# Feed-forward of a decoder trunk: 512-column prompt products and separate fp32 sample rows in place of three 344-column tiles

## The chip, the cores and the metric

One core of one Trainium2 chip runs the whole program. The metric is the device time of one execution in microseconds (us); the runs below are three executions of the kernel before, and the profile is one further execution.

## The reference, cut to what matters

`D_MODEL` is 1024, there are 1024 prompt tokens and 8 sample tokens (one each of 8 sequences), `D_FF` is 4096, all float32. The part that the change touches is the last step of the layer, computed for both token groups with the same weights but with their own modulation (shift, scale, gate):

```python
h = rmsnorm(x, norm2_g[l]) * (1 + sc2) + sh2
x = x + g2 * (jnp.square(jax.nn.relu(h @ w_ff1[l])) @ w_ff2[l])
```

After it comes one more `rmsnorm`, whose result is stored.

## The kernel before, in words

Activations lie transposed: `xT` holds, for each of 8 blocks of 128 features, a row of N = 1032 columns (1024 prompt tokens, then the 8 sample tokens). A matmul therefore takes a 128x128 piece of a weight as the stationary operand and columns of tokens as the moving one. To keep float32 accuracy at fp32r speed, weight and activation are each split in two: ScalarE (ACT) rounds a raw weight tile `wraw` to `whi` (`high`, L526 to L532), GpSimd (POOL) subtracts and leaves the rest in `wlo` (`low`, L451 to L456); activations are `hhi`/`hlo` after the norm and `hid_hi`/`hid_lo` after the squared ReLU. A product is the sum of three: `whi*hi + whi*lo + wlo*hi`. The 1032 columns are taken as NT = 3 tiles of TW = 344, each into its own PSUM bank of an accumulator pair `acc[2][3]` (`product`, L1225 to L1236):

```python
for w, x in ((whi, hi), (whi, lo), (wlo, hi)):
    for t in range(NT):
        nc.tensor.matmul(out[:, t, 0:TW], w[:, slot, b, :], x[:, k, t * TW:(t + 1) * TW], ...)
```

The feed-forward walks over 64 weight units of 512 KB, numbered from `U_FF`: in 8 groups, four units of `w_ff1` (`up`, L1477: 8 blocks, so 72 matmuls a unit) and, one group later, four units of `w_ff2` (`down`, L1492: two output chunks of 4 blocks, 72 matmuls a unit). `wraw`, `whi` and `wlo` have two slots each. SyncE (SP) loads unit u once `wlo` of u-2 is done (`load_ff`, L380); ACT makes `whi` of u once TensorE (PE) has finished the product that used its slot. The first two up units are interleaved (`products_of_two`, L1238), since their activations come block by block. Results of `up` are squared by ACT and VectorE (DVE) (`hidden`, L664 and L1102), those of `down` are added to `xT` by DVE (`residual`, L943, and `residual_sample` for the 8 sample columns). The last four down units (L1555 to L1574, `part`) go tile by tile, so that the final norm and the stores can follow each tile. GpSimd normalises the 8 sample columns (`sample_h`, L466) before PE starts on the feed-forward (L1502). The groups run in hardware loops on every engine (PE's at L1512). Earlier in the program `modulate_cols` (L1337) and `modulate` (L1360) multiply 9 condition rows, padded to 32, by raw float32 weights: the weights are the moving operand, and the array is used as four column tiles of 32 (`tile_position`).

Of the kernel before, what the change touches and what calls it, by code (L numbers as in the profile page):

```python
# [105 lines left out]
LAG = 2  # L106
SQ = {2: 0, 3: CONV_C, 4: CONV_C + KD}
# [3 lines left out]
def decoder_trunk(nc, x_prompt, x_sample, c_prompt, c_sample, state_pool, state_sconv, state_conf,  # L111
# [11 lines left out]
    with ctx:  # L123
# [11 lines left out]
        vecT = sb("vecT", [P, 84])  # L135
        tapT = sb("tapT", [P, CK * CONV_C])
        cT = sb("cT", [P, KD, 32])
        A1 = sb("A1", [P, KD, R])
        A2 = sb("A2", [P, KD, R])
        pw = sb("pw", [P, POOL_C, P])  # L140
        past_pool = sb("past_pool", [P, POOL_C, S])
        past_sconv = sb("past_sconv", [P, CONV_C, S])
        past_conf = sb("past_conf", [P, CONV_C, S])
        head_rc = sb("head_rc", [P, POOL_C, PAD])
        gate_s = sb("gate_s", [P, KD, S])
        hs = sb("hs", [P, KD, S])
        sample_sq = sb("sample_sq", [P, S])
        small = sb("small", [P, KD, S])
        last_cols = sb("last_cols", [P, 2, P])
        states_out = sb("states_out", [P, 2, P])  # L150
        sumsq = sb("sumsq", [P, R])
        rstd = sb("rstd", [P, R])

# [96 lines left out]
        xs_updated = sem("xs_updated")  # L250
        rows_full = sem("rows_full")
# [13 lines left out]
        def flat(ap):  # L265

            return ap[:, :, 0:TW]

# [57 lines left out]
        def _(sp):  # L326
# [53 lines left out]
            def load_ff(u, slot, src, k):  # L380
                sp.wait_ge(wlo_ready, u - 1)
                sp.dma_start(wraw[:, slot, :].rearrange("p (k n) -> p k n", k=k), src
                             ).then_inc(w_loaded[slot], 16)

            def load_up(u0, f0):
                for j in range(FG):
                    load_ff(u0 + j, (U_FF + j) % 2, w1v[:, :, bass.ds((f0 + j) * P, P)], KD)

            def load_down(u0, f0):
                for j in range(FG):  # L390
                    load_ff(u0 + j, (U_FF + j) % 2, w2v[:, bass.ds(f0, FG), j * 256:(j + 1) * 256], FG)

            load_up(U_FF, 0)
            with sp.Fori(0, NG - 1) as g:
                load_up(U_FF + 4 + g * 8, g * FG + FG)
                load_down(U_FF + 8 + g * 8, g * FG)
# [18 lines left out]
        def _(pool):  # L415
# [15 lines left out]
            const(nc.gpsimd.memset(sumsq[:], 1.0))  # L431
            for w in work:
                const(nc.gpsimd.memset(w[:, 0:PAD], 0.0))
# [32 lines left out]
            def sample_h(A, shift, k0, k1):  # L466

                n = k1 - k0
                xs = xT[:, k0:k1, T:N]
                h = hs[:, k0:k1, :]  # L470
# [3 lines left out]
                link(nc.gpsimd.tensor_tensor(h, h, modT[:, shift + k0:shift + k1, 1:R], ALU.add))  # L474
# [7 lines left out]
            for k in range(KD):  # L482
                if k == LAG:
                    low(1, 1, 8)
                pool.wait_ge(gains_ready, k + 1)
                sample_h(A1, 0, k, k + 1)
# [4 lines left out]
            sample_h(A2, 3 * KD, 0, KD)  # L491
            with pool.Fori(U_FF + 2, U_END - FG, 2) as u:
                low(u, U_FF % 2, 8)
                low(u + 1, (U_FF + 1) % 2, 8)
# [7 lines left out]
        def _(act):  # L502
# [161 lines left out]
            def hidden(at, slot, j):  # L664
                act.wait_ge(psum_full, C_FF + at + 1)
                act.wait_ge(freed_v, V_FF + at)
                nc.scalar.activation(tiled(wk[0]), flat(acc[:, (C_FF + j) % 2, :, :]), ACT.Relu  # L667
                                     ).then_inc(relu_ready, 1)
                act.wait_ge(freed_v, V_FF + at + 1)
                nc.scalar.activation(hid_hi[:, slot + j, :], wk[1 + j % 2][:], ACT.Copy  # L670
                                     ).then_inc(hid_hi_ready, 1)

            def high_ff(j0, pairs, last):

                u = U_FF + j0 + 2
                high(u, u % 2, 8, u // 2 + 1 + pairs, C_FF + last)

            for j in range(FG):
                high_ff(j, 0, j)
                hidden(j, 0, j)  # L680

            def step(g, slot, highs=FG):

                for j in range(FG):
                    high_ff(4 + j, g * 4, g * 12 + 4 + j)
                    hidden(g * 12 + 4 + j, slot, j)
                for j in range(highs):
                    high_ff(8 + j, g * 4, g * 12 + 9 + 2 * j)

            with act.Fori(0, NG - 2, 2) as g:  # L690
                step(g, FG)
                step(g + 1, 0)
            step(NG - 2, FG, 2)
            act.wait_ge(psum_full, C_FF + AT_LAST - KD)
            for u in range(U_END - FG, U_END):
                act.wait_ge(w_loaded[u % 2], 16 * (u // 2 + 1))
                nc.scalar.activation(split_at(whi, u), wraw[:, u % 2, :].rearrange("p (k n) -> p k n", n=P),
                                     ACT.Copy).then_inc(whi_ready, 1)

# [26 lines left out]
        def _(dve):  # L726
# [375 lines left out]
            def hidden(at, f, slot, j):  # L1102
                dve.wait_ge(psum_full, C_FF + at + 1)
                dve.wait_ge(relu_ready, f + 1)
                q = wk[1 + j % 2]
                nc.vector.scalar_tensor_tensor(tiled(q), flat(acc[:, (C_FF + j) % 2, :, :]), 0.0, tiled(wk[0]),  # L1106
# [3 lines left out]
                nc.vector.tensor_tensor(hid_lo[:, slot + j, :], q[:], hid_hi[:, slot + j, :].bitcast(F32),  # L1110
                                        ALU.subtract).then_inc(hid_lo_ready, 1)

            def down(at, updated):

                for d in range(KD):
                    dve.wait_ge(psum_full, C_FF + at + d + 1)
                    if d == 0:
                        dve.wait_ge(x_updated, updated)
                    residual(C_FF + d, d, 5 * KD)
                residual_sample(5 * KD, V_FF + at + KD, updated + 2)  # L1120

            for j in range(FG):
                hidden(j, j, 0, j)

            def step(g, slot):
                for j in range(FG):
                    hidden(g * 12 + 4 + j, g * FG + FG + j, slot, j)
                down(g * 12 + 8, g * 2 + 4)

            with dve.Fori(0, NG - 2, 2) as g:  # L1130
                step(g, FG)
                step(g + 1, 0)
            step(NG - 2, FG)

# [42 lines left out]
            for t in range(NT):  # L1177
                for d in range(KD):
                    if d >= 2:
                        add_part(t, d - 1)  # L1180
                    part(t * KD + d, last_bank(t * KD + d), 5 * KD)
                    if t and d == 1:
                        mean_of_tile(t - 1)
# [12 lines left out]
        def _(pe):  # L1196
# [28 lines left out]
            def product(out, slot, blocks, hi, lo, ready=None):  # L1225


                for i, (b, k) in enumerate(blocks):
                    if ready:
                        ready(k)  # L1230
                    for w, x in ((whi, hi), (whi, lo), (wlo, hi)):
                        for t in range(NT):
                            last = nc.tensor.matmul(out[:, t, 0:TW], w[:, slot, b, :], x[:, k, t * TW:(t + 1) * TW],  # L1233
# [4 lines left out]
            def products_of_two(u0, outs, nth, ahead=0, before=None):  # L1238


                for step in range(KD + LAG + ahead):
                    if before:
                        before(step)
                    for j in range(2):
# [5 lines left out]
                        for w, x in ((whi, hhi), (wlo, hhi), (whi, hlo)):  # L1250
                            if j == 0 and w is whi:
                                pe.wait_ge(hhi_ready if x is hhi else hlo_ready, nth * KD + k + 1)
                            for t in range(NT):
                                last = nc.tensor.matmul(outs[j][:, t, 0:TW], w[:, (u0 + j) % 2, k, :],  # L1254
                                                        x[:, k, t * TW:(t + 1) * TW],
# [141 lines left out]
            for u in range(U_FF):  # L1397
# [10 lines left out]
                if u == 0:  # L1408
# [4 lines left out]
                    products_of_two(0, [chunk_of(n), chunk_of(n + 1)], 0, COLS_AHEAD, cols_and_sample)  # L1413
# [63 lines left out]
            def up(at, j0, pairs, first=0):  # L1477

                for j in range(first, FG):
                    pe.wait_ge(wlo_ready, U_FF + j0 + j + 1 + pairs * 2)  # L1480
                    freed_before(at + j)
                    product(acc[:, (C_FF + j) % 2, :, :], (U_FF + j) % 2, [(b, b) for b in range(KD)], hhi, hlo
                            ).then_inc(psum_full, 1)

            def freed_before(at):

                if isinstance(at, int) and at < 2:
# [4 lines left out]
            def down(at, j0, pairs, f, slot):  # L1492
                pe.wait_ge(hid_lo_ready, f)
                for j in range(FG):
                    pe.wait_ge(wlo_ready, U_FF + j0 + j + 1 + pairs * 2)
                    for dd in range(2):
                        d = 2 * j + dd
                        freed_before(at + d)
                        product(acc[:, (C_FF + d) % 2, :, :], (U_FF + j) % 2,
                                [(2 * b + dd, slot + b) for b in range(FG)], hid_hi, hid_lo).then_inc(psum_full, 1)  # L1500
# [7 lines left out]
            def step(g, slot):  # L1508
                up(g * 12 + 4, 4, g * 4)
                down(g * 12 + 8, 8, g * 4, g * FG + FG, FG - slot)  # L1510

            with pe.Fori(0, NG - 2, 2) as g:  # L1512
                step(g, FG)
                step(g + 1, 0)
            step(NG - 2, FG)
# [12 lines left out]
            def tile_sums(t):  # L1528

                pe.wait_ge(ms_ready, 3 + t)  # L1530
                for d in (0, KD - 1):
# [24 lines left out]
            for t in range(NT):  # L1556
                for d in range(KD):
                    i, u = t * KD + d, U_END - FG + d // 2
                    if t == 0:
                        pe.wait_ge(wlo_ready, u + 1)  # L1560

# [43 lines left out]
```

## Time and profile before

| | |
|---|---|
| runs of the kernel before | 1146.77, 1147.46, 1150.07 us; median 1147.46 us |
| profiled execution | span 1144.4 us from its first to its last instruction; its own time stands nowhere on the page; the median lies 3.1 us above the span |
| busy in the span | PE 97%, its weight loads (PEld) 94%, DVE 46%, ACT 21%, POOL 22% |
| chain that ended last | PE 83%, DVE 12% |
| mean granted TensorE clock | 0.983 of full speed |

PE is TensorE's matmuls, PEld its weight loads, which run beside them. A matmul's record reaches from its start to the end of its drain, so records of one stream overlap: the pace of a stream is the distance of the starts, not the mean duration. A float32 (not fp32r) matmul of the source leaves two records, one for each of its two passes. SPq is the queue in which SyncE issues transfers.

### The profile page before, as it was taken

How to read it: one execution, taken by the hardware profiler on the slowest of the kernel's cores; microseconds unless marked ns; L12 is line 12 of the kernel's file. 1: busy time of each engine (PE TensorE's matmuls, PEld its weight loads, DVE VectorE, ACT ScalarE, POOL GpSimd, SP SyncE). 2: the span in 40 equal slices, each digit the busy share in tenths (PEclk: the TensorE clock that was granted, in tenths of full speed). 3: DMA queues.
4: the chain of work that ended last, by engine and by line, in shares of the span. 5: the costliest groups of instructions: out<-in, count | busy, mean ns of one | idle time of the engine just before them, and what ended most of it. 6: DMA issues, size and time to landing. Idle time of an engine off the chain costs nothing.

```text
span 1144.4 us, 16468 instructions
## 1 busy us (share of the span) xinstructions
PE 1105.7 (97%) x7055; PEld 1075.7 (94%) x7055; DVE 531.5 (46%) x670; ACT 244.6 (21%) x269; POOL 255.7 (22%) x190
## 2 busy tenths in 40 slices
PE   6899999996999999999999999999999999999996
PEld 5688889996999899999999999999999999999996
DVE  5897699999566742132222133222222223222355
ACT  6321121110233432211210211220221120122111
POOL 2731122121122212222221222121212121212200
PEclk8899999998999899999999999999999999999999
DMA  9978211110111111111111111111111111111212
GB/s 282 321 287 313 54 38 40 53 35 13 47 46 54 35 38 56 38 56 37 56 38 57 38 56 37 56 37 57 38 56 38 56 38 56 38 56 38 74 50 99
DMA packets 97172, 83.15 MB, mean 73 GB/s; under 512 B 2663, under 2 KB 92718, under 8 KB 95039
## 3 DMA queue, kind: packets, MB, share of 16 engines
q1 hardware_dynamic: 96350, 80.87, 22.7%
q8 instruction: 59, 0.97, 0.3%
q10 hardware_dynamic: 417, 0.65, 0.2%
q0 software_dynamic: 336, 0.58, 0.2%
q14 instruction: 10, 0.08, 0.0%
HBM read 77.77 MB, written 4.81 MB: 72 GB/s over the span
## 4 chain that ended last, share of the span: by engine, by line
PE 83%; DVE 12%; issue 1%; DMA 1%; SPq 1%; ACT 1%; POOL 0%; DVEq 0%; POOLq 0%; ACTq 0%
PE acc L1233 70%; DVE dc L892 7%; PE acc L1254 4%; PE modps L1367 1%; DMA ada<-in_w_ada 1%; PE acc L1524 1%; PE acc L1522 1%; PE acc L1523 1%; PE modps L1345 1%; DVE work L1020 1%; DVE work L911 1%; PE tps L1265 1%; PE acc L1551 1%; DVE work L1174 1%; PE acc L1294 1%
## 5 line engine op out<-in xcount | busy, mean ns | idle before, releaser
L456 POOL TENSOR_TENSOR wlo<-wraw,whi 128x1024 fp32r<-128x1024 f32 (+2 forms) x89 | 210.3, 2363 | 794.8 <-ACT whi L531 794.8
L531 ACT ACTIVATE whi<-wraw 128x1024 fp32r<-128x1024 f32 (+2 forms) x89 | 90.9, 1021 | 673.7 <-PE acc L1233 635.6
L1233 PE MATMUL acc<-hhi,whi 128*128 128x344 f32 x1080 | 230.3, 322 | 2.4 <-issue 1.7
L1233 PE MATMUL acc<-hlo,whi 128*128 128x344 f32 x1080 | 228.9, 320 | 0.0
L1233 PE MATMUL acc<-hhi,wlo 128*128 128x344 f32 x1080 | 228.0, 319 | 0.0
L1233 PEld LDWEIGHTS acc<-hhi,whi 128*128 128x128 f32 x1080 | 181.2, 188 | 7.3 <-issue 7.1
L1233 PEld LDWEIGHTS acc<-hlo,whi 128*128 128x128 f32 x1080 | 182.6, 189 | 0.0
L1233 PEld LDWEIGHTS acc<-hhi,wlo 128*128 128x128 f32 x1080 | 180.1, 188 | 0.0
L948 DVE SCALAR_TENSOR_TENSOR xT<-acc,modT,xT 128x688 f32<-128x688 f32 x72 | 67.2, 933 | 226.7 <-PE acc L1233 226.0
L1106 DVE SCALAR_TENSOR_TENSOR work<-acc,work 128x1032 f32<-128x1032 f32 x32 | 39.4, 1232 | 249.8 <-ACT work L667 249.8
L1233 PE MATMUL acc<-hid_hi,whi 128*128 128x344 f32 x672 | 142.2, 320 | 0.0
L1233 PE MATMUL acc<-hid_lo,whi 128*128 128x344 f32 x672 | 142.0, 319 | 0.0
L1233 PE MATMUL acc<-hid_hi,wlo 128*128 128x344 f32 x672 | 141.9, 319 | 0.0
L892 DVE SCALAR_TENSOR_TENSOR dc<-glu,tapT,dc 128x1023 f32<-128x1023 f32 (+14 forms) x90 | 134.5, 1495 | 2.9
L1233 PEld LDWEIGHTS acc<-hid_lo,whi 128*128 128x128 f32 x672 | 113.0, 188 | 0.0
L1233 PEld LDWEIGHTS acc<-hid_hi,whi 128*128 128x128 f32 x672 | 112.5, 188 | 0.0
L1233 PEld LDWEIGHTS acc<-hid_hi,wlo 128*128 128x128 f32 x672 | 112.4, 188 | 0.0
L1110 DVE TENSOR_TENSOR hid_lo<-work,hid_hi 128x1032 fp32r<-128x1032 f32 x32 | 39.5, 1233 | 39.1 <-ACT hid_hi L670 39.1
L670 ACT ACTIVATE hid_hi<-work 128x1032 fp32r<-128x1032 f32 x32 | 34.1, 1067 | 42.1 <-DVE work L1106 42.1
L950 DVE SCALAR_TENSOR_TENSOR xT<-acc,modT,xT 128x336 f32<-128x336 f32 x72 | 40.2, 558 | 0.0
L1233 PE MATMUL acc<-yab_hi,whi 128*128 128x344 f32 x120 | 27.2, 337 | 9.5 <-DVE yab_lo L1029 8.9
L667 ACT ACTIVATE work<-acc 128x1032 f32<-128x1032 f32 x32 | 32.5, 1015 | 0.0
(181 smaller groups left out, 982.2 us busy)
## 6 DMA issues: line engine op xcount, KB each, us to landing
wraw<-in_w_ff SPq DMA_DIRECT2D x64, 512.0 KB, 3.9
ada<-in_w_ada SPq DMA_DIRECT2D x16, 1024.0 KB, 8.2
wraw<-in_w_in SPq DMA_DIRECT2D x17, 512.0 KB, 4.7
ada<-in_w_ada SPq DMA_DIRECT2D x16, 512.0 KB, 7.4
xrow<-in_x_prompt SPq DMA_DIRECT2D x8, 512.0 KB, 8.6
out<-work SPq DMA_DIRECT2D x6, 512.0 KB
wraw<-in_w_out SPq DMA_DIRECT2D x8, 320.0 KB, 3.2
wraw<-in_w_out SPq DMA_DIRECT2D x4, 384.0 KB, 3.2
```

The costliest lines, as they stand in the source:

```text
L456: nc.gpsimd.tensor_tensor(o, a, b, ALU.subtract).then_inc(wlo_ready, 1)
L531: nc.scalar.activation(whi[:, slot, 0:n, :].rearrange("p k n -> p (k n)"), wraw[:, slot, 0:n * P], ACT.Copy).then_inc(whi_ready, 1)
L667: nc.scalar.activation(tiled(wk[0]), flat(acc[:, (C_FF + j) % 2, :, :]), ACT.Relu).then_inc(relu_ready, 1)
L670: nc.scalar.activation(hid_hi[:, slot + j, :], wk[1 + j % 2][:], ACT.Copy).then_inc(hid_hi_ready, 1)
L892: ins = nc.vector.scalar_tensor_tensor(dc[:, c, s:T], glu[:, c, 0:T - s], tapT[:, tap:tap + 1], dc[:, c, s:T], ALU.mult, ALU.add)
L911: link(nc.vector.tensor_tensor(dst[lo:P, PAD:PAD + T], src[lo:P, PAD:PAD + T], src[lo:P, PAD - w:PAD - w + T], ALU.add))
L948: nc.vector.scalar_tensor_tensor(pair(xT[:, d, 0:2 * TW]), ps[:, 0:2, 0:TW], g1, pair(xT[:, d, 0:2 * TW]), ALU.mult, ALU.add)
L950: nc.vector.scalar_tensor_tensor(xT[:, d, 2 * TW:T], ps[:, 2, 0:w2], g1, xT[:, d, 2 * TW:T], ALU.mult, ALU.add)
L1106: nc.vector.scalar_tensor_tensor(tiled(q), flat(acc[:, (C_FF + j) % 2, :, :]), 0.0, tiled(wk[0]), ALU.max, ALU.mult).then_inc(freed_v, 1)
L1110: nc.vector.tensor_tensor(hid_lo[:, slot + j, :], q[:], hid_hi[:, slot + j, :].bitcast(F32), ALU.subtract).then_inc(hid_lo_ready, 1)
L1233: last = nc.tensor.matmul(out[:, t, 0:TW], w[:, slot, b, :], x[:, k, t * TW:(t + 1) * TW], start=(i == 0 and w is whi and x is hi), stop=( ...
L1254: last = nc.tensor.matmul(outs[j][:, t, 0:TW], w[:, (u0 + j) % 2, k, :], x[:, k, t * TW:(t + 1) * TW], start=(k == 0 and w is whi and x is ...
```

## The change

For all 32 up units and the first 28 down units the three tiles of 344 become two of 512 that hold prompt tokens alone (`TILES_FF`; the last four down units keep theirs). The 8 sample tokens go through the feed-forward as rows, in plain float32 over `wraw`, with the weights as the moving operand and four column tiles of 32. For each pair of up units `sample_up` (16 matmuls of 128 columns) is followed, one product later, by a copy of the rows on ACT (`sample_rows`), two transposes on PE (`sample_turn`) and a short sum and square on DVE (`hidden_sample`); for each pair of down units `sample_down` does 8 matmuls of 256 columns into the third banks, which accumulate over the groups. At the end ACT copies that sum (L713 and L737 of the new file), PE transposes it (8 transposes) and DVE adds it to `xT` (`sample_sum`). The loads of units now also wait until the pair's sample rows have been computed, and the loops are written out.

```diff
+TILES_FF = ((0, HALF), (HALF, HALF))
...
             def load_ff(u, src, k):
                 sp.wait_ge(wlo_ready, u - 1)
+                if U_FF <= u - 2 < U_END - FG:
+                    sp.wait_ge(smp_done, batch_of(u - 2) + 1)
...
+            def sample_up(n, u):
+                raw_pair(u)
+                if n:
+                    pe.wait_ge(srow_ready, n)
+                for k in range(KD):
+                    q = k % 4
+                    for j in range(2):
+                        last = nc.tensor.matmul(modps[32 * q:32 * q + 32, j * P:(j + 1) * P], hs[:, k, :],
+                                                wraw[:, (u + j) % 2, k * P:(k + 1) * P],
...
+                                                tile_position=(0, 32 * q), skip_group_check=True)
+            def sample_turn(n):
+                pe.wait_ge(srow_ready, n + 1)
+                if n:
+                    pe.wait_ge(hid_s_ready, n)
+                for j in range(2):
+                    last = nc.tensor.transpose(tps[:, j * P:(j + 1) * P], srow[:, j * P:(j + 1) * P], ident[:])
+            def sample_down(g, u, j):
+                raw_pair(u)
+                pe.wait_ge(hid_s_ready, 2 * g + 2)
+                for i in range(2):
+                    for b in range(FG):
+                        last = nc.tensor.matmul(acc[32 * b:32 * b + 32, j // 2, 2, i * 256:(i + 1) * 256],
+                                                hid_s[:, g * FG + b, :], wraw[:, (u + i) % 2, b * 256:(b + 1) * 256],
...
+            def up(g, u0, at, first=0):
+                for j in range(first, FG):
+                    if j % 2 == 0:
+                        sample_up(2 * g + j // 2, u0 + j)
+                    pe.wait_ge(wlo_ready, u0 + j + 1)
+                    freed_before(at + j)
+                    product(ff_bank(j), (u0 + j) % 2, [(b, b) for b in range(KD)], hhi, hlo, tiles=TILES_FF
                             ).then_inc(psum_full, 1)
+                    if j % 2 == 0:
+                        sample_turn(2 * g + j // 2)
...
-            pe.wait_ge(h_sample_ready, KD + 1)
+            def first_sample(step):
+                if step == 5:
+                    pe.wait_ge(h_sample_ready, KD + 1)
+                    sample_up(0, U_FF)
...
-            products_of_two(U_FF, [chunk_of(C_FF), chunk_of(C_FF + 1)], 1)
-            up(0, 0, 0, 2)
+            products_of_two(U_FF, [chunk_of(C_FF), chunk_of(C_FF + 1)], 1, TILES_FF, 0, first_sample)
+            sample_turn(0)
+            up(0, U_FF, 0, 2)
```

The first place is PE's order at the end of the two interleaved up units. In the kernel before (a row names the output, then the moving and the stationary operand or the reverse):

```order
L1254 MATMUL acc<-hhi,wlo 128x344 x3
L1254 MATMUL acc<-hlo,whi 128x344 x3
L1233 MATMUL acc<-hhi,whi 128x344 [waits freed_v,wlo_ready]
L1233 MATMUL acc<-hhi,whi 128x344 x2
L1233 MATMUL acc<-hlo,whi 128x344 x3
L1233 MATMUL acc<-hhi,wlo 128x344 x3
```

The same place in the change (`modps` and `tps` are the two spare PSUM banks, `hs` the normalised sample columns, `srow` the copied rows):

```order
L1329 MATMUL acc<-hlo,whi 128x512 x2
L1583 MATMUL tps<-ident,srow 128x128 [waits srow_ready]
L1583 MATMUL tps<-ident,srow 128x128
L1571 MATMUL modps<-wraw,hs 32x128 [waits srow_ready,w_loaded0,w_loaded1]
L1571 MATMUL modps<-wraw,hs 32x128 x15
L1308 MATMUL acc<-hhi,whi 128x512 [waits freed_v,wlo_ready]
L1308 MATMUL acc<-hhi,whi 128x512
L1308 MATMUL acc<-hlo,whi 128x512 x2
L1308 MATMUL acc<-hhi,wlo 128x512 x2
```

Threes of 344 columns have become twos of 512, and two transposes and 16 sample matmuls stand between the products. The second place is PE's seam from an up unit to a down unit, in the kernel before:

```order
L1233 MATMUL acc<-hhi,wlo 128x344 x3
L1493 REGISTER_ALU
L1495 REGISTER_ALU [waits hid_lo_ready]
L1490 REGISTER_ALU [waits wlo_ready]
L1233 MATMUL acc<-hid_hi,whi 128x344 [waits freed_v]
L1233 MATMUL acc<-hid_hi,whi 128x344 x2
L1233 MATMUL acc<-hid_lo,whi 128x344 x3
```

and in the change (`hid_s`: the squared sample columns):

```order
L1308 MATMUL acc<-hhi,wlo 128x512 x2
L1592 MATMUL acc<-wraw,hid_s 32x256 [waits hid_s_ready,w_loaded0,w_loaded1]
L1592 MATMUL acc<-wraw,hid_s 32x256 x7
L1308 MATMUL acc<-hid_hi,whi 128x512 [waits freed_v,hid_lo_ready,wlo_ready]
L1308 MATMUL acc<-hid_hi,whi 128x512
L1308 MATMUL acc<-hid_lo,whi 128x512 x2
```

Eight sample matmuls of 256 columns have come in ahead of the down product, and the register work of the loop has gone.

## Rows read from the trace of the kernel before

**Rows 1.** The page: engines, and the chain that ended last by line.

```profile
PE 1105.7 (97%) x7055; PEld 1075.7 (94%) x7055; DVE 531.5 (46%) x670; ACT 244.6 (21%) x269; POOL 255.7 (22%) x190
...
PE acc L1233 70%; DVE dc L892 7%; PE acc L1254 4%; PE modps L1367 1%; DMA ada<-in_w_ada 1%; PE acc L1524 1%; PE acc L1522 1%; PE acc L1523 1%; PE modps L1345 1%; DVE work L1020 1%; DVE work L911 1%; PE tps L1265 1%; PE acc L1551 1%; DVE work L1174 1%; PE acc L1294 1%
```

**Rows 2.** Chain in order of time, feed-forward: start us, us, what.

```profile
391.72 1.33 POOL hlo L476
393.10 22.96 PE acc L1254 x144
416.06 204.30 PE acc L1233 x1296
620.36 0.75 issue
621.11 181.86 PE acc L1233 x1152
802.97 0.92 issue
803.89 272.66 PE acc L1233 x1728
```

**Rows 3.** Busy time by stretch (columns: us, then engines, clock, DMA).

```profile
393.10:1076.20 683.10, 681.43 (x4319) 680.87 (x4320) 188.91 (x253) 135.85 (x132) 149.01 (x62) 1.00 0.16 48
```

**Rows 4.** PE's timeline, fp32r stream at the low clock (start us, us, what).

```profile
279.50 1.06 PE L1233 MATMUL acc<-yab_lo,whi 128*128 128x344 f32 x3
280.36 1.06 PE L1233 MATMUL acc<-yab_hi,wlo 128*128 128x344 f32 x3
281.22 1.06 PE L1233 MATMUL acc<-yab_hi,whi 128*128 128x344 f32 x3
```

**Rows 5.** PE by stretch: us, busy (records), granted clock, DMA.

```profile
278.60:282.00 3.40, 3.40 (x12) 0.50 0.00 0
...
385.30:386.50 1.20, 1.20 (x5) 1.00 0.00 0
```

**Rows 6.** PE's timeline, a float32 product of 344 columns, six passes.

```profile
385.10 1.90 PE L1294 MATMUL acc<-work,ones 128*128 128x344 f32 x6
```

**Rows 7.** Durations of one record by line, ns: min/median/max.

```profile
L1294 PE MATMUL acc<-work,ones x18: 452/452/942, 25.3 to 386.5; 128*128 128x344 f32 x18
L1345 PE MATMUL modps<-ada,cT x128: 379/384/636, 23.4 to 54.7; 128*32 128x256 f32 x128
L1367 PE MATMUL modps<-ada,cT x128: 592/592/617, 69.9 to 130.4; 128*32 128x512 f32 x128
L1233 PE MATMUL acc<-hhi,whi x1080: 315/320/582, 73.5 to 1029.9; 128*128 128x344 f32 x180
```

**Rows 8.** PE's timeline, the last fp32r matmuls before a 9 us pause.

```profile
268.94 0.64 PE L1233 MATMUL acc<-yab_hi,wlo 128*128 128x344 f32 x3
278.48 0.94 PE L1233 MATMUL acc<-yab_hi,whi 128*128 128x344 f32 x2 [8.90 <-DVE yab_lo L1029]
```

**Rows 9.** PE's timeline, eight 256-column float32 matmuls in column tiles.

```profile
41.74 1.07 PE L1345 MATMUL modps<-ada,cT 128*32 128x256 f32 x16
42.74 0.74 PE L1254 MATMUL acc<-hhi,whi 128*128 128x344 f32 x3
43.32 0.63 PE L1254 MATMUL acc<-hhi,wlo 128*128 128x344 f32 x3
```

**Rows 10.** PE's timeline, from the fp32r stream into column tiles, transposes and back.

```profile
99.11 0.64 PE L1233 MATMUL acc<-hlo,whi 128*128 128x344 f32 x3
99.59 0.64 PE L1233 MATMUL acc<-hhi,wlo 128*128 128x344 f32 x3
100.16 2.78 PE L1367 MATMUL modps<-ada,cT 128*32 128x512 f32 x24
102.87 0.66 PE L1377 MATMUL tps<-ident,work 128*128 128x128 f32 x4
103.28 0.72 PE L1233 MATMUL acc<-hhi,whi 128*128 128x344 f32 x3
```

**Rows 11.** Start of the feed-forward on DVE (start us, us, what).

```profile
390.26 1.28 DVE L821 SCALAR_TENSOR_TENSOR hlo<-work,modT,hhi 128x1024 fp32r<-128x1024 f32 x1
...
392.79 1.34 DVE L821 SCALAR_TENSOR_TENSOR hlo<-work,modT,hhi 128x1024 fp32r<-128x1024 f32 x1
```

**Rows 12.** The page: making a weight unit ready, and its load.

```profile
L456 POOL TENSOR_TENSOR wlo<-wraw,whi 128x1024 fp32r<-128x1024 f32 (+2 forms) x89 | 210.3, 2363 | 794.8 <-ACT whi L531 794.8
L531 ACT ACTIVATE whi<-wraw 128x1024 fp32r<-128x1024 f32 (+2 forms) x89 | 90.9, 1021 | 673.7 <-PE acc L1233 635.6
...
wraw<-in_w_ff SPq DMA_DIRECT2D x64, 512.0 KB, 3.9
```

More of the change, by code:

```diff
@@ L106 @@
 LAG = 2
+HALF = 512
+TILES_ALL = tuple((t * TW, TW) for t in range(NT))
+TILES_FF = ((0, HALF), (HALF, HALF))
 SQ = {2: 0, 3: CONV_C, 4: CONV_C + KD}
@@ L267, in flat, with halves, ff_bank, batch_of @@
             return ap[:, :, 0:TW]
+        def halves(ap):
+            return ap[:, 0:2, :].rearrange("p t w -> p (t w)")
+        def ff_bank(c):
+            return acc[:, (C_FF + c) % 2, :, :]
+        def batch_of(u):
+            return (u - U_FF) // 2
         def tiled(ap):
@@ L490, in _ @@
             pool.wait_ge(gains_ready, KD + 1)
[L491 to L494, printed above, removed]
+            sample_h(A2, 3 * KD, 0, KD, False)
+            pool.wait_ge(new_stored, 16 * (2 * POOL_C + 4 * CONV_C))
+            nc.gpsimd.memset(hid_s[:], 0.0).then_inc(hid_s_zero, 1)
+            for u in range(U_FF + 2, U_END - FG):
+                low(u, u % 2, 8)
             for u in range(U_END - FG, U_END):
@@ L690, in _, with sample_rows, high_ff @@
[L690 to L693, printed above, removed]
+            def sample_rows(n, u):
+                act.wait_ge(smp_done, batch_of(u) + 1)
+                if n:
+                    act.wait_ge(smp_turned, n)
+                nc.scalar.activation(srow[:, 0:2 * P], modps[:, 0:2 * P], ACT.Copy).then_inc(srow_ready, 1)
+            def high_ff(u, last):
+                high(u, u % 2, 8, u // 2 + 1, C_FF + last)
@@ new lines, in up @@
+            def up(g, u0, at):
+                for j in range(FG):
+                    if j % 2 == 0:
+                        sample_rows(2 * g + j // 2, u0 + j)
+                    high_ff(u0 + j + 2, at + j)
+                    hidden(at + j, FG * (g % 2), j)
+            up(0, U_FF, 0)
+            for g in range(NG - 1):
+                up(g + 1, U_FF + 4 + 8 * g, 12 * g + 4)
+                for j in range(FG if g < NG - 2 else 2):
+                    high_ff(U_FF + 10 + 8 * g + j, 12 * g + 9 + 2 * j)
@@ L1115, in down @@
+            def down(at):
                 for d in range(KD):
                     dve.wait_ge(psum_full, C_FF + at + d + 1)
[L1117 to L1133, printed above, removed]
+                    if at == 8 and d == 0:
+                        dve.wait_ge(x_updated, 4)
+                    x = xT[:, d, 0:T]
+                    nc.vector.scalar_tensor_tensor(x, halves(ff_bank(d)), modT[:, 5 * KD + d, 0:1], x,
+                                                   ALU.mult, ALU.add).then_inc(freed_v, 1)
+            up(0, 0)
+            for g in range(NG - 1):
+                up(g + 1, 12 * g + 4)
+                down(12 * g + 8)
@@ L1223, in freed, with product @@
                     pe.wait_ge(v_ready, name[1] + 1)
-            def product(out, slot, blocks, hi, lo, ready=None):
+            def product(out, slot, blocks, hi, lo, ready=None, tiles=TILES_ALL):
                 for i, (b, k) in enumerate(blocks):
@@ L1231, in product @@
                     for w, x in ((whi, hi), (whi, lo), (wlo, hi)):
-                        for t in range(NT):
-                            last = nc.tensor.matmul(out[:, t, 0:TW], w[:, slot, b, :], x[:, k, t * TW:(t + 1) * TW],
+                        for t, (c0, cw) in enumerate(tiles):
+                            last = nc.tensor.matmul(out[:, t, 0:cw], w[:, slot, b, :], x[:, k, c0:c0 + cw],
                                                     start=(i == 0 and w is whi and x is hi),
@@ L1236, in product, with products_of_two @@
                 return last
-            def products_of_two(u0, outs, nth, ahead=0, before=None):
+            def products_of_two(u0, outs, nth, tiles, ahead=0, before=None):
                 for step in range(KD + LAG + ahead):
@@ L1474, in _ @@
             keep_clock(WARM[2])
[L1477 to L1483, printed above, removed]
             def freed_before(at):
-                if isinstance(at, int) and at < 2:
+                if at < 2:
                     freed(C_FF + at - 2)
@@ L1490, in freed_before, with raw_pair @@
                     pe.wait_ge(freed_v, V_FF - 1 + at)
-            def down(at, j0, pairs, f, slot):
-                pe.wait_ge(hid_lo_ready, f)
+            def raw_pair(u):
+                for v in (u, u + 1):
+                    pe.wait_ge(w_loaded[v % 2], 16 * (v // 2 + 1))
+            def sample_up(n, u):
[7 more added lines that the diff above has]
+                                                wraw[:, (u + j) % 2, k * P:(k + 1) * P],
+                                                start=(k < 4 and j == 0), stop=(k >= 4),
+                                                tile_position=(0, 32 * q), skip_group_check=True)
+                last.then_inc(smp_done, 1)
@@ L1494, in down @@
+            def down(g, u0, at):
+                slot = FG * (g % 2)
                 for j in range(FG):
-                    pe.wait_ge(wlo_ready, U_FF + j0 + j + 1 + pairs * 2)
+                    if j % 2 == 0:
+                        sample_down(g, u0 + j, j)
+                    pe.wait_ge(wlo_ready, u0 + j + 1)
+                    pe.wait_ge(hid_lo_ready, g * FG + FG)
                     for dd in range(2):
```

158 lines of the change are left out of this document (106 added, 52 removed).

## The prediction

> **What bounds the kernel now.** I read the page first: PE's matmuls are busy for 97% of the span, and 74% of the chain that ended last is two lines of PE matmuls into `acc`, L1233 and L1254 [rows 1]. Then the chain in order of time: from 393.10 us on, the feed-forward is one unbroken run of PE matmuls, 144 + 1296 + 1152 + 1728 of them, with two breaks of 0.75 and 0.92 us where a hardware loop of PE turns round, and nothing but POOL's last sample instruction ahead of it [rows 2]. The stretch view over exactly the part that the change rewrites, from the first feed-forward matmul to the first tile-wise one, gives the number that everything hangs on: 683.10 us, of which 681.43 us hold 4320 matmuls, at the full granted clock (1.00, that is 2.4 GHz), while DVE is busy 189 us, ACT 136 us and POOL 149 us [rows 3]. So PE alone sets the time there. One 344-column matmul costs 681.43 / 4320 = 157.7 ns, start to start. What the other engines save or get is off the path, and what counts is how long PE takes for the same columns in another form.
>
> **The pace of a 512-column fp32r matmul** is the large term, and no row shows one. So I ask what the 157.7 ns are made of. 344 columns at 2.4 GHz are 143.3 ns, so 14.4 ns are extra. At the low clock (0.50, 1.2 GHz [rows 5]) three of the same matmuls start 0.86 us apart [rows 4], 286.7 ns each, which is 344 / 1.2 with no extra at all. A plain float32 pass, which takes two cycles a column, has starts (1.90 - 0.452) / 5 = 289.6 ns apart [rows 6, 7] at the full clock [rows 5]: 286.7 plus 2.9. So only about 3 ns belong to the hand-over between matmuls; the other 11 appear only where a fresh column is wanted every 0.417 ns. The durations say the same: 452, 379 and 592 ns for float32 passes of 344, 256 and 512 columns are the streaming time (286.7, 213.3, 426.7) plus 165.5 of drain each, but fp32r's 320 ns leave 154.5 for 344 columns, not 143.3 [rows 7]. Nor is it the next weight load that disturbs it: the last three matmuls before a pause of 9 us, when nothing is loaded, last as long (0.64 us for the three [rows 8]) as all the others do [rows 10].
>
> Two readings remain: a slower feed, 154.5 / 344 = 0.449 ns a column, or a fee of 11 ns a matmul. A fee in fixed time would show at the low clock as well, where the three starts leave no room for it, unless it is hidden there. I take the feed. Then 512 columns cost 512 x 0.449 + 3.2 = 233.1 ns. The bounds: 234.7 if all of 157.7 scales, 227.7 with a fixed fee (213.3 + 11.2 + 3.2), and 216.2 (213.3 + 2.9) if the extra vanishes in a longer matmul as it does in float32.
>
> The Trainium skill (TensorE: Matmul & The Clock Gate, Back-to-back issue gap) gives a warm gap of N/2.4 + 2.5 ns. By that 344 columns would take 145.8 ns, and the trace has 157.7, so for fp32r the measurement decides; its estimate for 512 columns is 215.8 ns, with which the sum below would end at 1130 instead of 1180 us.
>
> **The change part by part.**
>
> - Products: 32 up units and 28 down units, 60 x 72 = 4320 matmuls, become 60 x 48 = 2880. 2880 x 233.1 = 671.3 us instead of 681.4: **-10.1 us**. (At 216.2: -58.8; at 227.7: -25.7; at 234.7: -5.5.)
> - `sample_down`: 14 visits of 8 float32 matmuls of 256 columns in four column tiles. L1345 is just this: from its start at 41.74 to the next stream 1.00 us, and the first three matmuls after it take 0.74 instead of 0.63 [rows 9]. Into it: the stream would have gone on at 99.59 + 0.47 = 100.06, the tiles start at 100.16 [rows 10], 0.10 more. 1.21 us a visit, 14 visits: **+16.9**.
> - `sample_up`: 16 visits of 16 matmuls of 128 columns: as many columns, 2048, and twice the instructions. Between 1.21 us (the four tiles work side by side, 0.85 of it streaming) and 3.8 us (32 passes of 107 ns one after another, plus 0.36) a visit. I take 1.21, since in L1345 too the two passes of a matmul follow each other on one tile and the four tiles still overlapped (16 passes of 213 ns in 1.07 us): **+19.4**.
> - `sample_turn`: 16 times two transposes. Four take 103.28 - 102.87 = 0.41 us [rows 10]; two take 0.2, with 0.1 to enter and 0.1 to leave as above: **+6.4**. The eight transposes at the end, likewise: **+1.0**.
> - Loops written out: the breaks of 0.75 and 0.92 us [rows 2] go: **-1.7**.
> - Start: PE no longer waits until 393.10 for POOL's sample columns [rows 2], but DVE delivers the blocks of `hlo` only from 391.54 on and 2.5 us apart [rows 11], so PE waits for the second and third block instead; with 12 x 0.233 = 2.8 us a block it then catches up. **0**, within 1 us.
> - At nothing: the copies on ACT, the sums on DVE and POOL's memset, under engines that are busy a fifth to a quarter of the stretch [rows 3]. DVE's three residual instructions become one. The new wait of the loads: SP now issues units u+2 and u+3 only after the sample visit at the start of product u, and behind it in SP's queue stand only later loads. A load takes 3.9 us and the two splits 1.0 and 2.4 [rows 12], and the split of u+2 has to wait for the end of product u, some 11 us (48 x 0.233), anyway. If that cover went, PE would stand up to 6 us at each pair. `sample_turn` waits for ACT's copy, which was issued a whole product earlier.
>
> Sum: -10.1 + 16.9 + 19.4 + 6.4 + 1.0 - 1.7 = **+32 us**. The durations come from the one profiled execution, whose span is 1144.4 us and whose own time is not on the page; set on the median of the runs, 1147.5, the sum gives **1180 us**, 2.8% slower. The whole trade turns at (681.4 - 42.0) / 2880 = 222 ns a matmul.
>
> **The rivals.**
>
> 1. *The extra vanishes at 512 columns* (the other side: faster). Place: each matmul of the stretch; price 216.2 ns, -58.8 us, so 1147.5 - 58.8 + 42.0 = **1131 us**. It decides below 222 ns. For it: float32 passes, whose streaming time is 287 ns and more, and matmuls at the low clock show no extra [rows 4, 6], so it might be a least duration of some 155 ns that a longer stream covers; the skill's rule above amounts to this. Against it: those streams ask for columns at half the rate, so they cannot tell a slow feed from a least duration, and the float32 transposes of rows 10 follow each other every 0.1 us, so there is no such minimum for matmuls in general.
> 2. *A fixed fee.* 227.7 ns, 1147.5 - 25.7 + 42.0 = **1164 us**. For it: fewer matmuls pay it; against it: rows 4.
> 3. *The sample rows run one tile after the other.* `sample_up` puts two matmuls, four passes, in a row on the same tile, L1345 only one. 16 x (3.8 - 1.2) = 41 us more: **1221 us** with the forecast's pace, 1172 with that of rival 1. Against it: the overlap in rows 9, although passes of one tile are neighbours there as well.
>
> **How the numbers follow.** Slow feed with side-by-side tiles 0.44; rival 1 0.27; rival 2 0.19; rival 3 0.10. The likeliest is the feed, hence 1180 us; its own range, from a partly fixed fee to transitions that cost half as much again, is 1166 to 1197. Since rival 1 holds more than two chances in ten, the range goes down to it and a little past it, for cheaper transitions: 1128. Upwards it stops at 1200, which leaves out rival 3. What a measurement of this kernel can tell from no change is about 0.3%, 3.4 us. Only rival 1 and its mixture with cheap transitions end faster by more than that: 0.28. A stop within 3.4 us needs a pace within 1.2 ns of 222: 0.03. Slower: 0.69.
>
> **What would show it.** In the profile after, the pace of the 512-column stream, read from starts of neighbouring pairs: 0.466 us a pair bears out the feed, 0.455 the fee, 0.432 rival 1, and the duration of one record would be near 395, 390 or 379 ns. L1571 should take about 1.0 us a visit from its start to the product behind it, 3.5 if the tiles queue. PE should show no idle time on SP's loads or ACT's copies in the feed-forward; a row with such a releaser and more than a few us would make the terms set at nothing wrong. The forecast is wrong if the pace is under 222 ns, whatever the rest does.

## The result, and the profile after

The changed kernel takes 1175.97 us (median of four runs, 1175.55 to 1176.51) beside 1147.44 us for the kernel before (1146.77 to 1150.07): 1.0243 times as long, 95% interval 1.0229 to 1.0256, or 28.5 us more. The forecast was 1180 us. The profiled execution took 1175.61 us with a span of 1173.8 us, 29.4 us more than the span before.

The page has the engines' line and the chain by engine (compare [rows 1]):

```profile
PE 1136.0 (97%) x6391; PEld 956.7 (82%) x6391; DVE 512.5 (44%) x581; ACT 250.2 (21%) x288; POOL 254.8 (22%) x190
...
PE 82%; DVE 13%; SPq 2%; issue 1%; DMA 1%; ACT 1%; DVEq 0%; ACTq 0%
```

PE is as full as it was, with 664 records fewer and 30 us more: fewer, longer matmuls, and more time in them. DVE and POOL lose a little, and in the feed-forward PE waits for them only at its start (1.7 us on DVE's `hlo`, shown below).

The stretch view from the first feed-forward matmul to the first tile-wise one (us, then PE, PEld, DVE, ACT, POOL, clock, DMA share and GB/s) answers to [rows 3]:

```profile
392.34:1104.93 712.59, 710.83 (x3651) 560.50 (x3649) 173.11 (x165) 142.67 (x152) 149.78 (x63) 1.00 0.16 47
```

The same stretch was 683.28 us long before (393.10 to 1076.38). The whole loss is here: 29.3 of the 29.4 us. The clock is full in both, and PE is idle for 1.8 us of 712.6 (1.7 of 683.3 before). So the question is only what PE does in it, and the chain in order of time (start us, us, what) shows that [rows 2]:

```profile
398.51 7.69 PE acc L1329 x32
...
419.89 11.35 PE acc L1308 x48
431.46 11.15 PE acc L1308 x48
443.66 11.37 PE acc L1308 x48
...
491.20 22.50 PE acc L1308 x96
514.70 22.48 PE acc L1308 x96
```

The unbroken stream has become pieces. A pair of up products repeats after 443.66 - 419.89 = 23.77 us, a pair of down units after 514.70 - 491.20 = 23.50 us, and both hold 96 matmuls of 512 columns. PE's timeline at one visit of each kind, and at one turn, answers to [rows 9, 10] (start us, us from the first start to the last end, what):

```profile
441.52 0.62 PE L1308 MATMUL acc<-hlo,whi 128*128 128x512 f32 x2
441.98 0.63 PE L1308 MATMUL acc<-hhi,wlo 128*128 128x512 f32 x2
442.54 1.12 PE L1571 MATMUL modps<-wraw,hs 128*32 128x128 f32 x32
443.59 0.74 PE L1308 MATMUL acc<-hhi,whi 128*128 128x512 f32 x2
444.17 0.63 PE L1308 MATMUL acc<-hlo,whi 128*128 128x512 f32 x2
...
454.87 0.38 PE L1583 MATMUL tps<-ident,srow 128*128 128x128 f32 x2
...
513.08 0.62 PE L1308 MATMUL acc<-hid_hi,wlo 128*128 128x512 f32 x2
513.63 1.07 PE L1592 MATMUL acc<-wraw,hid_s 128*32 128x256 f32 x16
514.63 0.74 PE L1308 MATMUL acc<-hid_hi,whi 128*128 128x512 f32 x2
```

Undisturbed pairs start 0.46 to 0.47 us apart, as forecast (0.466). An up visit holds the stream from 442.54 to 443.59, 1.05 us; it begins 0.10 us later than the next pair would have (441.98 + 0.465), and the first pair behind it takes 0.58 instead of 0.465. A down visit is the same with 1.00 us. That is the picture of L1345 before [rows 9], and the forecast had taken its numbers over. The durations of single records (ns, min/median/max) close this part (compare [rows 7]):

```profile
L1308 PE MATMUL acc<-hid_hi,wlo x448: 387/394/404, 492.2 to 1104.7; 128*128 128x512 f32 x150
```

394 ns where the slow feed asked for 395, the fixed fee for 390 and the rival for 379.

### The profile page after: what moved, and what is told of

It reads as the page before. It is cut to its first block, busy times and chain, and to the rows that moved or that the text cites. A ratio compares the mean times of both kernels' runs of the same rounds, so it can differ in the third digit from the quotient of the medians.

```text
span 1173.8 us, 14625 instructions
## 1 busy us (share of the span) xinstructions
PE 1136.0 (97%) x6391; PEld 956.7 (82%) x6391; DVE 512.5 (44%) x581; ACT 250.2 (21%) x288; POOL 254.8 (22%) x190
## 4 chain that ended last, share of the span: by engine, by line
PE 82%; DVE 13%; SPq 2%; issue 1%; DMA 1%; ACT 1%; DVEq 0%; ACTq 0%
PE acc L1308 67%; DVE dc L940 7%; PE acc L1329 3%; PE modps L1571 1%; PE modps L1442 1%; SPq L371 1%; PE acc L1592 1%; PE acc L1644 1%; PE acc L1642 1%; PE acc L1643 1%; DVE work L1068 1%; DVE work L959 1%; PE tps L1340 1%; DMA ada<-in_w_ada 1%; PE acc L1672 1%
## 5 line engine op out<-in xcount | busy, mean ns | idle before, releaser
L1308 PE MATMUL acc<-hhi,whi 128*128 128x512 f32 (+1 forms) x840 | 230.5, 367 | 0.8 <-ACT work L656 0.6
L1308 PE MATMUL acc<-hlo,whi 128*128 128x512 f32 (+1 forms) x840 | 227.0, 363 | 0.0
L1308 PE MATMUL acc<-hhi,wlo 128*128 128x512 f32 (+1 forms) x840 | 226.5, 362 | 0.0
L1188 DVE SCALAR_TENSOR_TENSOR xT<-acc,modT,xT 128x1024 f32<-128x1024 f32 x56 | 71.9, 1284 | 226.1 <-PE acc L1308 226.1
L1154 DVE SCALAR_TENSOR_TENSOR work<-acc,work 128x1024 f32<-128x1024 f32 x32 | 39.2, 1224 | 274.0 <-ACT work L703 274.0
L1308 PE MATMUL acc<-hid_hi,whi 128*128 128x512 f32 x448 | 141.9, 398 | 0.0
L1308 PE MATMUL acc<-hid_hi,wlo 128*128 128x512 f32 x448 | 140.6, 395 | 0.0
L1308 PE MATMUL acc<-hid_lo,whi 128*128 128x512 f32 x448 | 140.5, 395 | 0.0
L1158 DVE TENSOR_TENSOR hid_lo<-work,hid_hi 128x1024 fp32r<-128x1024 f32 x32 | 39.2, 1225 | 38.7 <-ACT hid_hi L705 38.7
L705 ACT ACTIVATE hid_hi<-work 128x1024 fp32r<-128x1024 f32 x32 | 34.0, 1061 | 45.0 <-DVE work L1154 45.0
```

The source lines that it names most:

```text
L705: nc.scalar.activation(hid_hi[:, slot + j, 0:T], wk[1 + j % 2][:, 0:T], ACT.Copy).then_inc(hid_hi_ready, 1)
L1154: nc.vector.scalar_tensor_tensor(q, halves(ff_bank(j)), 0.0, wk[0][:, 0:T], ALU.max, ALU.mult).then_inc(freed_v, 1)
L1158: nc.vector.tensor_tensor(hid_lo[:, slot + j, 0:T], q, hid_hi[:, slot + j, 0:T].bitcast(F32), ALU.subtract).then_inc(hid_lo_ready, 1)
L1188: nc.vector.scalar_tensor_tensor(x, halves(ff_bank(d)), modT[:, 5 * KD + d, 0:1], x, ALU.mult, ALU.add).then_inc(freed_v, 1)
L1308: last = nc.tensor.matmul(out[:, t, 0:cw], w[:, slot, b, :], x[:, k, c0:c0 + cw], start=(i == 0 and w is whi and x is hi), stop=(i == len( ...
```

## The experiments

**1. What a matmul costs by width and type.** 222 matmuls into the spare bank, ahead of the feed-forward of the kernel before:

```diff
             keep_clock(WARM[2])
...
+            for i in range(24):
+                nc.tensor.matmul(modps[:, 0:512], (y0, y1)[i % 2][:, 0:P], y0[:, 0:512], start=True, stop=True)
...
+            bf = ones[:].bitcast(mybir.dt.bfloat16)
+            for i in range(24):
+                nc.tensor.matmul(modps[:, 0:256], bf[:, 0:P], bf[:, 0:256], start=True, stop=True)
```

> The kernel before with 222 matmuls into the spare bank ahead of the feed-forward, in streams of one width and type: 344, 512 (two weights in turn), 512 (one weight), 256 in fp32r, then 256, 512, 344 columns in bf16, then 344 and 128 in fp32r. Slow feed of four-byte operands (0.449 ns a column and about 3 ns): starts 233 ns apart at 512, 118 at 256, 61 at 128, 157.7 at 344, the same with one weight; bf16 at 2.4 GHz with the same 3 ns: 216, 146 and 110 ns. Rival, the extra belongs to the load of a fresh weight: 512 columns with one weight fall to 216 ns, and bf16 keeps an extra of 11 ns (227, 157, 121). Rival, a fixed fee of 11 ns a matmul: 121 at 256 and 68 at 128.

PE's timeline has one row for each stream:

```profile
391.64 4.86 PE L1478 MATMUL modps<-yc_hi 128*128 128x344 f32 x30
396.34 5.68 PE L1480 MATMUL modps<-yc_hi 128*128 128x512 f32 x24
401.86 5.64 PE L1482 MATMUL modps<-yc_hi 128*128 128x512 f32 x24
407.34 2.98 PE L1484 MATMUL modps<-yc_hi 128*128 128x256 f32 x24
410.17 2.79 PE L1486 MATMUL modps<-ones 128*128 128x256 bf16 x24
412.80 5.34 PE L1488 MATMUL modps<-ones 128*128 128x512 bf16 x24
417.98 3.66 PE L1491 MATMUL modps<-ones 128*128 128x344 bf16 x24
421.36 4.05 PE L1494 MATMUL modps<-yc_hi 128*128 128x344 f32 x24
425.24 2.79 PE L1496 MATMUL modps<-yc_hi 128*128 128x128 f32 x24
427.87 0.69 PE L1254 MATMUL acc<-hhi,whi 128*128 128x344 f32 x3
```

From the start of one stream to the start of the next, divided by the matmuls of the stream, fp32r takes 230 ns at 512 columns (5.52 / 24), 228 with one weight, 118 at 256 and 156.7 at 344 (4.70 / 30); bf16 takes 110 at 256 and 215.8 at 512. The seam of two streams makes this uncertain by some 0.1 us, 4 ns a matmul. Inside a stream there is no seam: a row's length less its last record, over the 23 distances in between, gives 117.4 ns for fp32r at 256 columns ((2.98 - 0.28) / 23), 230 at 512, and for bf16 109.4, 145.7 (344 columns, last record 0.308 us) and 215.7. So fp32r is slower than bf16 by some 8, 11 and 14 ns at 256, 344 and 512 columns. The extra goes with the four-byte operands and it grows with the width, which speaks against a fixed fee (121 ns at 256 columns). At 512 columns alone this experiment would not decide it: 230 lies between the feed's 233 and the fee's 228, and why this stream is 2.5 ns faster than that of the feed-forward (next experiment) was not tried.

The stream with one weight throughout shows that a change of weight costs nothing to speak of. It does not take the weight load away: each of its 24 matmuls has one, of 188 ns, and in bf16 the loads are short too (98 ns). Whether the load of a four-byte weight slows the matmul that it runs beside is answered by the changed kernel. PEld's timeline at the down visit shown above:

```profile
513.63 0.59 PEld L1592 LDWEIGHTS acc<-wraw,hid_s 128*32 128x32 f32 x16 [0.36 <-issue]
```

PEld is idle for 0.36 us ahead of the visit, so the last product matmul there streams with no load beside it. Yet none of the 448 records of its kind above is shorter than 387 ns, where bf16 takes 379 at this width. As far as the ends of records can be trusted, it is the moving columns and not the loads that carry the extra.

The Trainium skill (TensorE: Matmul & The Clock Gate, Back-to-back issue gap) gives N/2.4 + 2.5 ns as the warm gap of isolated matmuls: the bf16 stream agrees (215.8), fp32r does not. One stream missed the expectation: 128 columns of fp32r take 110 ns, not 61. Below some width something else sets the pace; what it is was not tried, and no fp32r product of the feed-forward is that narrow.

**2. The products without the sample rows.**

```diff
             def up(g, u0, at, first=0):
                 for j in range(first, FG):
-                    if j % 2 == 0:
-                        sample_up(2 * g + j // 2, u0 + j)
...
-                    if j % 2 == 0:
-                        sample_turn(2 * g + j // 2)
...
-                    if j % 2 == 0:
-                        sample_down(g, u0 + j, j)
```

> The changed kernel without sample_up, sample_turn and sample_down and what waits for them, so the eight sample tokens go without their feed-forward; the 512-column products, the written-out loops and the transposes at the end stay. If the loss is the sample visits and the products give 10 to 12 us as forecast: 1147.4 - 12 - 1.7 + 1 = 1135 us, and the difference to the changed kernel, some 41 us, is the price of the 30 visits and 16 turns. Rival, the visits are cheap and the loss sits in waits of the new order (loads, hidden sums, start): over 1150 us.

1134.8 us, 0.9879 of the kernel before (0.9852 to 0.9906). Its chain has one piece where the changed kernel has dozens:

```profile
400.74 18.87 PE acc L1322 x80
419.61 647.44 PE acc L1301 x2784
```

647.28 us from the first of the 2784 matmuls to the first tile-wise one at 1066.89 are 232.5 ns each. From its own first matmul at 394.57 the stretch is 672.3 us long: 11.0 less than before, 40.3 less than with the sample rows. This splits the result: the wide products and the written-out loops earn 11 us, the sample rows cost 40.

**3. The order of the sample matmuls.**

```diff
-                for k in range(KD):
-                    q = k % 4
-                    for j in range(2):
+                for j in range(2):
+                    for k in range(KD):
+                        q = k % 4
```

> The changed kernel with the loops of sample_up exchanged, so that neighbouring matmuls always go to different column tiles. Tiles work side by side whatever the order (forecast): 1176 us within 1.5 us, and 1.05 us from the first to the last record of a visit. Rival, two matmuls in a row on one tile hold each other up: 16 visits lose 0.3 us or more each, 1171 us or less.

1173.71 us (1172.69 to 1174.77), between the two. The trace decides:

```profile
441.63 1.08 PE L1571 MATMUL modps<-wraw,hs 128*32 128x128 f32 x32
...
465.37 1.08 PE L1571 MATMUL modps<-wraw,hs 128*32 128x128 f32 x32
```

A visit takes 1.08 us from its first start to its last end instead of 1.12, and a pair 23.74 instead of 23.79 us: 16 x 0.05 = 0.8 us, not the 5 of the rival. Two matmuls in a row on one tile hold each other up by next to nothing. Of the 1.6 us between the two profiled spans (1173.8 and 1172.2) the other half lies ahead of the feed-forward, which starts at 391.50 instead of 392.34 us (last section).

**4. The loops alone.**

```diff
-            with pe.Fori(0, NG - 2, 2) as g:
+            for g in range(0, NG - 2, 2):
                 step(g, FG)
                 step(g + 1, 0)
```

> The kernel before with TensorE's loop over the feed-forward groups written out and nothing else changed. Forecast: the two breaks of 0.75 and 0.92 us go, 1147.4 - 1.7 = 1145.7 us. Rival, the breaks hid a wait that shows in their place: 1147.4 us.

1146.2 against 1147.56 us, 0.9986 (0.9972 to 1.0001): the time alone cannot tell it from no change. The chain can: 4176 matmuls in one piece, 658.32 us, where the kernel before needs 660.49 from 416.06 to 1076.55 [rows 2].

```profile
419.71 658.32 PE acc L1233 x4176
```

2.2 us, a little more than the two breaks.

**5. Two-byte operands for the correction terms.** If four-byte operands are what is slow, the other way to be rid of it is to make them short:

```diff
-                    for w, x in ((whi, hi), (whi, lo), (wlo, hi)):
+                    for n, (w, x) in enumerate(terms(slot, b, k, hi, lo, short)):
...
+                    return ((whi[:, slot, b, :], hi[:, k, :]), (wb[:, slot, b, P:2 * P], lo[:, k, 0:N]),
+                            (wb[:, slot, b, 0:P], lo[:, k, N:2 * N]))
```

(`wb` holds `wlo` and `whi` in bf16 in the space of `wlo`, the activations likewise.)

> The kernel before, in its 344-column tiles with the sample tokens inside; in the whole feed-forward the two correction products take bf16 operands (whi and hi once more in bf16 from ScalarE, wlo and lo written as bf16), the main product stays fp32r. If the extra over 2.4 GHz belongs to the feed of four-byte operands, 3072 of the 4608 matmuls of the feed-forward go from 157.7 to 145.8 ns (two-byte streams in the first experiment: 215.8 at 512 columns): 1147.5 - 36.6 = 1111 us. Rival, a change of type between neighbouring matmuls costs as much as it saves, or ScalarE's added copies hold the stream up: 1147 us or more.

1124.28 us, 0.979 of before (0.9774 to 0.9807): 24 us less, two thirds of what was expected. The timeline shows most of what is missing, first in the stream, then in the tile-wise part:

```profile
599.70 1.05 PE L1264 MATMUL acc<-hidb,wb 128*128 128x344 bf16 x6
600.47 0.75 PE L1264 MATMUL acc<-hid_hi,whi 128*128 128x344 f32 x3
601.06 1.05 PE L1264 MATMUL acc<-hidb,wb 128*128 128x344 bf16 x6
...
1054.32 0.44 PE L1555 MATMUL acc<-hid_hi,hhi 128*128 128x344 f32 x1
1054.60 0.32 PE L1556 MATMUL acc<-hidb,hb 128*128 128x344 bf16 x1
1054.76 0.31 PE L1557 MATMUL acc<-hidb,hb 128*128 128x344 bf16 x1
1054.79 0.43 PE L1555 MATMUL acc<-hid_hi,hhi 128*128 128x344 f32 x1
```

A block of nine matmuls takes 1.36 us; 3 x 157.7 + 6 x 145.8 would be 1.348. In the tile-wise part, where the type changes after every one or two matmuls, three take 0.46 to 0.47 us, nearly as long as in fp32r throughout (0.472 in the kernel before); 157.7 + 2 x 145.8 would be 0.449. So a change of type there and back costs some 14 to 18 ns, together some 9 us of the 12.6 missing. Of the rest, 1.8 us are waits that the kernel before does not have: in the first two up units PE is idle for 0.63, 0.41 and 0.30 us until DVE and ACT have made the next block, and for 0.50 us until POOL has made `wb`. The rival's added copies thus hold the stream up a little, at its start.

**6. The sample rows of the up units twice.**

```diff
-                for k in range(KD):
+                for k in list(range(KD)) * 2:
```

> The changed kernel with each of the 16 visits of sample_up done twice over (32 matmuls instead of 16, the second pass writing the same sums). Four tiles side by side: the visit grows by its streaming alone, 2048 x 2 / 4 columns at 0.417 ns plus 8 x 3 ns, 0.88 us, 16 visits: 14 us more, 1190 us; then 0.4 us of a visit are transitions. Rival, a visit is mostly a fixed cost of entering and leaving: under 7 us more. Rival, the tiles queue: 40 us more or beyond.

1188.61 us (1187.77 to 1189.26), 12.6 more than the changed kernel. PE's timeline:

```profile
443.73 2.02 PE L1571 MATMUL modps<-wraw,hs 128*32 128x128 f32 x64
...
468.41 2.03 PE L1571 MATMUL modps<-wraw,hs 128*32 128x128 f32 x64
```

A pair now takes 24.68 us instead of 23.79: 0.89 us for the second pass, where 0.88 was expected. (The 0.88 counts two cycles of 0.417 ns a column, as a float32 pass takes them [rows 6]; the expectation does not write that factor.) The stretch from the first feed-forward matmul to the first tile-wise one is 14.3 us longer, 726.9 against 712.6 us, which is 16 x 0.89; the medians also hold what lies ahead of it. Four tiles do work side by side, and of the 1.24 us of a visit 0.35 are transitions.

**7. The transposes beside the visit.**

```diff
-                    if j % 2 == 0:
+                    if j % 2 == 1:
                         sample_turn(2 * g + j // 2)
```

(DVE's `hidden_sample` moves with them.)

> The changed kernel with the two transposes of sample_turn moved from the middle of a pair of up units to directly ahead of the next visit of sample_up. Forecast's reading, a way in and out of the stream costs 0.1 us each: some 0.1 to 0.2 us less per pair, 1 to 3 us in all, 1173 to 1175 us. Rival, the transposes cost only their own streaming: 1176 us within 0.5.

1174.06 us (1171.44 to 1175.60), which would fit the first reading; the trace does not:

```profile
440.39 0.38 PE L1583 MATMUL tps<-ident,srow 128*128 128x128 f32 x2
440.70 1.12 PE L1571 MATMUL modps<-wraw,hs 128*32 128x128 f32 x32
...
464.18 0.38 PE L1583 MATMUL tps<-ident,srow 128*128 128x128 f32 x2
464.49 1.12 PE L1571 MATMUL modps<-wraw,hs 128*32 128x128 f32 x32
```

The pair takes 464.49 - 440.70 = 23.79 us, as with the transposes in the middle. They cost their 0.22 us (two of 107 ns) wherever they stand, and no way in or out. The shorter time is again from ahead of the feed-forward: this execution begins its third block at 396.68 instead of 398.51 us, and from the first feed-forward matmul to the first tile-wise one it takes 712.6 us, as the changed kernel does.

**8. The short terms, grouped.** As the fifth, with all fp32r matmuls of a product first, then all bf16 ones, and PE's loop written out:

```diff
+                order = [(i, n) for i in range(len(blocks)) for n in range(3)]
+                if short:
+                    order.sort(key=lambda e: e[1] > 0)
```

> As the fifth experiment, but each product does all its fp32r matmuls first and then all its bf16 ones, so that the type changes twice a product instead of twice a block, and TensorE's loop is written out. If the fifth run fell short of its 36.6 us because each pair of type changes costs some 14 to 18 ns (1.362 us a block of nine matmuls against 3 x 157.7 + 6 x 145.8 = 1.348; 467 against 449 ns for each three in the last, tile-wise part): about 480 blocks x 14 = 6.7 us and 72 x 18 = 1.3 us come back, with the loop's 1.7: 1124.3 - 9.7 = 1114.6 us. Rival, a bf16 stream in the running feed-forward has a pace of its own above 145.8 ns: 1122 to 1124 us.

1116.64 us, 0.9711 of before (0.9675 to 0.9747), 2 us from what was expected. The timeline of one down product:

```profile
597.20 3.67 PE L1268 MATMUL acc<-hidb,wb 128*128 128x344 bf16 x24
600.59 2.17 PE L1268 MATMUL acc<-hid_hi,whi 128*128 128x344 f32 x12
602.60 3.67 PE L1268 MATMUL acc<-hidb,wb 128*128 128x344 bf16 x24
```

36 matmuls take 5.40 us, 150 ns each; 12 x 157.7 + 24 x 145.8 is 5.39. This is a version that beats both kernels, by 31 and by 59 us, with the old 344-column tiles and the sample tokens left inside them.

## Why the prediction was right, point by point

**The bound.** PE alone, at the full clock: borne out. No engine's work that I had set at nothing shows on the path. The new wait of the loads did not cost anything: of PE's 1.8 us of idle time in the stretch 1.7 end on DVE's `hlo` at the start, and none on SP's loads or ACT's copies. The weight loads (PEld) pause for some 0.35 us ahead of each of the 30 visits, named "issue", while the last product matmul streams; that is part of the transitions.

**The pace.** Forecast 233.1 ns, measured 232.5 in the second experiment. The reading behind it, a slow feed, was argued from the low clock and from the float32 passes; the first and the fifth experiment show by changing the type that the extra goes with four-byte operands, and the first that it grows with the width. Why such columns come slower no run shows. With 157.7 at 344 columns the line is 0.445 ns a column and 4.6 ns beside it, where I had taken 0.449 and 3.2. Rival 1 had the right number for the wrong type: 216 ns is what bf16 does. Rival 2 (227.7 ns) fell with 232.5 ns, 394 ns a record and 117 to 118 ns at 256 columns.

**The terms of the sum**, forecast and measured:

| term | forecast, us | measured, us | from |
|---|---|---|---|
| products | -10.1 | -11.8 | 681.4 - 2880 x 0.2325 |
| `sample_down`, 14 | +16.9 | +16.5 | 23.50 - 96 x 0.2325 = 1.18 each |
| `sample_up`, 16 | +19.4 | +19.8 | 23.78 - 22.32 - 0.22 = 1.24 each |
| `sample_turn`, 16 | +6.4 | +3.5 | 0.22 each |
| transposes at the end | +1.0 | +0.9 | two pieces of 0.44 in the chain of the second experiment |
| loops | -1.7 | -2.2 | fourth experiment |
| start | 0 | +1.0 | two waits of 0.86, start 0.76 earlier |
| sum | +32 | +27.7 | spans differ by 29.4 |

The one term clearly mis-sized is `sample_turn`: I had charged it 0.1 us to enter and 0.1 to leave, as in [rows 10], and the seventh experiment shows that it pays neither. The step in [rows 10] belongs to the change into and out of column tiles, not to the transposes. The start's +1.0 is that of these two executions: its 0.76 us differ from one execution to the next (last section). Some 1.7 us of the difference I could not place; about 1.0 of them is in the second experiment as well (672.3 us against 2880 x 0.2325 + 1.7 for the waits), so it is not the sample rows'. That 1180 came within 4 us is in small part luck: the terms as measured sum to 27.7, and the unplaced 1.7, for which the forecast had no term, brings the difference nearer to its 32.

**The start** went as described. PE's timeline, with the wait and what ended it in brackets:

```profile
394.51 0.63 PE L1329 MATMUL acc<-hhi,wlo 128*128 128x512 f32 x2
396.00 0.72 PE L1329 MATMUL acc<-hlo,whi 128*128 128x512 f32 x2 [0.85 <-DVE hlo L869]
...
398.51 0.73 PE L1329 MATMUL acc<-hlo,whi 128*128 128x512 f32 x2 [0.87 <-DVE hlo L869]
```

These are the second and third block's `hlo`, for which the forecast had PE wait in place of POOL's sample columns [rows 2, 11].

**Rival 3**, the queueing tiles, fell with the third and sixth experiment. The sum 1180 was set on the median; 4 us too much, of which the turns are 3.

## What to carry to other kernels

Ask what a wider matmul can save before making it wider: the hand-over between matmuls was some 3 to 5 ns of 158 here, so going from 344 to 512 columns could only win 1440 hand-overs of some 4.6 ns, 6.6 us or 1% of the stream. The eight sample columns cost 8 / 1032 of 681 us, 5.3 us, inside the tiles. The two together are the 11.8 us that the products won, and work split off to win them must cost less; as float32 rows the eight columns cost 40. And look at the operand type before the width: the two correction products in bf16, two thirds of the same stream, gave 31 us, with the 2 us of the written-out loop among them.

## What the runs showed that was not expected

- **A change of operand type costs.** Some 14 to 18 ns for fp32r to bf16 and back, enough to eat most of the gain when it comes every three matmuls (experiment 5: 8 of 24 ns are left), and next to nothing when it comes every 36 (experiment 8). The weight loads differ too, 188 to 190 ns a record for fp32r and 98 for bf16; whether the one comes from the other was not tried.
- **The low clock ahead of the feed-forward ends at different times** in executions whose code is the same up to there. The stretch view for PE (us, busy, clock, DMA) of the changed kernel:

```profile
385.00:387.00 2.00, 2.00 (x7) 0.50 0.00 0
387.00:389.00 2.00, 2.00 (x7) 0.81 0.00 0
```

and of the second experiment:

```profile
387.00:389.00 2.00, 2.00 (x8) 0.50 0.00 0
389.00:391.00 2.00, 2.00 (x7) 0.71 0.00 0
```

The clock comes back to 2.4 GHz some 2 us later in the second, in the middle of the norm's sums, and its feed-forward starts at 394.57 instead of 392.34 us. A change that is worth 1 or 2 us is better read from the stretch that it touches than from the time of the program: experiments 3 and 7 would have been misread by their medians.
